# Pair stage of a bidirectional RWKV-7 encoder on one core: a new order of work between the levels of its triangular solve

**Trace summary.** One profiled execution on the slowest core, in us unless ns is written; L12 is line 12 of the kernel. 1 busy time (PEld: TensorE's weight loads), 2 busy tenths in 40 slices (PEclk: granted clock), 3 DMA queues, 4 the chain that ended last, 5 costly groups with the idle time before them and its releaser, 6 DMA issues.

```text
span 1989.7 us, 45604 instructions
## 1 busy us (share of the span) xinstructions
PE 1711.0 (86%) x20212; PEld 1347.5 (68%) x20212; DVE 892.4 (45%) x1135; ACT 716.4 (36%) x1096; POOL 609.7 (31%) x314
## 2 busy tenths in 40 slices
PE   4999668888888888778999999968787699999995
PEld 2777257777777777555777888846565478888884
DVE  3755654465455444444333441045764454444103
ACT  3332233333333332235343332224443354444221
POOL 0432232222232120142333344433111334444443
PEclk8999889999999999889999999989898899999998
DMA  7231000111110100234654233201011123323321
GB/s 298 86 124 32 27 7 8 45 30 30 46 51 9 46 26 5 76 138 190 242 224 177 85 111 102 84 31 59 26 49 37 63 64 95 95 84 109 101 86 42
DMA packets 43883, 161.12 MB, mean 81 GB/s; under 512 B 3664, under 2 KB 18256, under 8 KB 40912
## 3 DMA queue, kind: packets, MB, share of 16 engines
q1 hardware_dynamic: 43728, 158.75, 23.2%
HBM read 156.64 MB, written 2.10 MB: 80 GB/s over the span
## 4 chain that ended last, share of the span: by engine, by line
PE 76%; DVE 13%; ACT 4%; POOL 3%; issue 2%; DMA 1%; ACTq 0%; DVEq 0%; SPq 0%; POOLq 0%
PE ps L531 14%; PE ps L532 14%; PE ps L533 14%; PE ps L794 3%; PE ps L632 2%; PE ps L633 2%; PE ps L634 2%; PE ps L558 2%; PE ps L830 2%; DVE x_res L1551 2%; DVE area L1800 1%; DVE area L1895 1%; PE ps L786 1%; PE ps L812 1%; DVE area L1481 1%
## 5 line engine op out<-in xcount | busy, mean ns | idle before, releaser
L1973 POOL TENSOR_TENSOR split_w<-raw_w,split_w 128x1024 fp32r<-128x1024 f32 (+1 forms) x148 | 380.8, 2573 | 739.2 <-ACT split_w L1135 739.2
L532 PE MATMUL ps<-h_lo_pad,split_w 128*128 128x512 f32 x800 | 320.8, 401 | 0.0
L531 PE MATMUL ps<-h_hi,split_w 128*128 128x512 f32 x704 | 283.0, 402 | 18.4 <-DVE h_lo_pad L1490 18.4
L1135 ACT ACTIVATE split_w<-raw_w 128x1024 fp32r<-128x1024 f32 (+1 forms) x148 | 167.2, 1130 | 354.1 <-PE ps L533 353.9
L533 PE MATMUL ps<-h_hi,split_w 128*128 128x512 f32 x704 | 279.5, 397 | 0.0
L531 PE MATMUL ps<-ff_hi,split_w 128*128 128x512 f32 x448 | 178.7, 399 | 9.0 <-DVE h_lo_pad L1490 9.0
L531 PEld LDWEIGHTS ps<-h_hi,split_w 128*128 128x128 f32 x704 | 133.7, 190 | 69.6 <-issue 29.5
L533 PE MATMUL ps<-ff_hi,split_w 128*128 128x512 f32 x448 | 175.6, 392 | 0.0
L532 PEld LDWEIGHTS ps<-h_lo_pad,split_w 128*128 128x128 f32 x800 | 151.8, 190 | 33.7 <-issue 0.5
L1565 DVE SCALAR_TENSOR_TENSOR ffs<-ffs,fcur 128x512 f32<-128x512 f32 x44 | 82.5, 1876 | 176.5 <-ACT ffs L1168 176.5
L533 PEld LDWEIGHTS ps<-h_hi,split_w 128*128 128x128 f32 x704 | 133.0, 189 | 31.8
(11 more groups left out here) (264 smaller groups left out, 3411.2 us busy)
## 6 DMA issues: line engine op xcount, KB each, us to landing
raw_w<-in_ffn_up SPq DMA_DIRECT2D x88, 512.0 KB, 3.6
raw_w<-in_ffn_down SPq DMA_DIRECT2D x32, 704.0 KB, 4.0
late_a<-in_ada_w SPq DMA_DIRECT2D x7, 2048.0 KB, 8.3
late_b<-in_ada_w SPq DMA_DIRECT2D x7, 2048.0 KB, 9.3
o_res<-in_proj_w SPq DMA_DIRECT2D x24, 512.0 KB, 3.6
area<-in_ada_w SPq DMA_DIRECT2D x12, 1024.0 KB, 6.1
area<-in_ada_w SPq DMA_DIRECT2D x4, 2048.0 KB, 21.3
x_res<-in_xT SPq DMA_DIRECT2D x2, 2048.0 KB, 11.7
```

The source lines that it names most:

```text
L531: mm(bank, wh[:, o:o + P], hi[:, t], start=(t == 0), stop=False)
L532: mm(bank, wh[:, o:o + P], lo[:, t], start=False, stop=False)
L1135: A(split_w[:, r % 2, 0, 0:cols], raw_w[:, r, 0:cols], ACT.Copy).then_inc(w_hi, 1)
L1973: G.tensor_tensor(split_w[:, r % 2, 1, 0:cols], raw_w[:, r, 0:cols], split_w[:, r % 2, 0, 0:cols].bitcast(F32), ALU.subtract).then_inc(w_l ...
```

**Old kernel.**

| What | Value |
|---|---|
| median of 3 runs | 1997.2 us (1995.46 to 2003.59) |
| the profiled execution, its time | 1991.52 us |
| its span, first to last instruction | 1989.7 us |
| mean granted clock of PE | 0.943 of full speed |
| busy share of the span: PE, PEld | 86%, 68% |
| DVE, ACT, POOL | 45%, 36%, 31% |
| chain that ended last: PE, DVE, ACT, POOL, issue | 76%, 13%, 4%, 3%, 2% |
| instruction fetches, 16 KB each (queue 8) | 134 packets, 2.20 MB |

**Task.**

```
def step(S, inp):
    r_t, w_t, k_t, v_t, a_t, b_t = inp
    sa = jnp.einsum('bhij,bhj->bhi', S, a_t)
    S = S * w_t[:, :, None, :] + sa[..., None] * b_t[:, :, None, :] + v_t[..., None] * k_t[:, :, None, :]
    return S, jnp.einsum('bhij,bhj->bhi', S, r_t)
...
y = (_wkv_scan(r4, dec4[0], kd4[0], v4, -kk, kk * a4[0], reverse=False)
     + _wkv_scan(r4, dec4[1], kd4[1], v4, -kk, kk * a4[1], reverse=True))
...
o = (yn + bonus).reshape(Bn, T, D).astype(h.dtype) * g
```

**Modification.** Nothing is computed differently, and no instruction of PE, nor any DMA, is added or removed. In each stage:

- **First factors.** POOL keeps the identity and the second mask of direction 0. Those of direction 1 go to DVE, right behind its two first masks, under a semaphore of their own (`ident_back`).
- **PE.** `select_half(2b+1)` moves from level 0 to before `solved(p, 0)`, `group_variance` from level 0 to before the levels, `lora_decays` from behind the factors of level 1 into level 2's wait for masks, `bonus_sum` from level 3's wait to level 4's.
- **Banks.** Direction 0 of the low-rank sums goes to bank 1, direction 1 to bank 7, so that `solved` waits for one sigmoid (`evac` 4r+1, 4r+3), not two.
- **ACT.** A sigmoid, an exponential and a square root of one column into a scratch tile `warm` bring the table in ahead of time: behind level 0's copies, behind level 2's copies, and at the end of level 4. The sigmoids of the decays move from level 1 to level 2, `modulation_columns(2b+1)` ahead of the square.
- **DVE.** `rates` moves from behind level 1 to behind level 2's masks, `decays_back` from ahead of level 4's masks to behind them.

The diff, cut to what the stages do:

```diff
@@ first_factors (PE) @@
-                pe.wait_ge(ident_in, 2 * q + 1)
+                pe.wait_ge(ident_in, q + 1)
...
-                pe.wait_ge(ident_in, 2 * q + 2)
+                pe.wait_ge(ident_back, q + 1)
@@ stage (PE) @@
                 if norms_:
                     group_mean(b)
+                if 0 <= b < ADA_PAIRS:
+                    select_half(2 * b + 1)
                 if scans:
                     solved(p, 0)
                 if solves:
                     first_factors(q)
+                if norms_:
+                    group_variance(b)
                 for l in range(LEVELS):
                     if solves:
                         level_system(q, l)
                     if l == 0:
                         if scans:
                             next_state(p, 0)
-                        if norms_:
-                            group_variance(b)
-                        if 0 <= b < ADA_PAIRS:
-                            select_half(2 * b + 1)
                         if prepares:
                             key_scales(r)
                     elif l == 1:
                         if scans:
                             if prepares:
-                                pe.wait_ge(evac, 4 * r + 2)
+                                pe.wait_ge(evac, 4 * r + 1)
                             solved(p, 1)
                     elif l == 2:
                         if scans:
                             from_state(p, 2)
+                        if prepares:
+                            lora_decays(r)
                     elif l == 3:
...
-                        if prepares:
-                            bonus_sum(r)
                     else:
                         if scans:
                             solved(p, 3)
+                        if prepares:
+                            bonus_sum(r)
                     if solves:
                         level_factors(q, l)
...
                     elif l == 1:
                         if scans:
                             next_state(p, 1)
-                        if prepares:
-                            lora_decays(r)
                     elif l == 2:
                         if scans:
                             if prepares:
-                                pe.wait_ge(evac, 4 * r + 4)
+                                pe.wait_ge(evac, 4 * r + 3)
                             solved(p, 2)
@@ ACT @@
+            def load_function(f):
+
+                A(warm[:], ct[:, K_EPS:K_EPS + 1], f)
...
                     if l == 2 and scans:
                         right_sides(p, 2)
+                    if l == 2 and prepares:
+                        decays(r)
...
                     if l == 0:
+                        if prepares:
+                            load_function(ACT.Sigmoid)
                         if scans:
                             right_sides(p, 1)
                         if prepares:
                             rates(r)
-                    elif l == 1:
+                    elif l == 2:
                         if prepares:
-                            decays(r)
+                            load_function(ACT.Exp)
...
                             exponentials(r, 1)
+                            load_function(ACT.Sqrt)
@@ stage (DVE) @@
+                    dve.wait_ge(sys, 2 * q + 2)
+                    own(V.tensor_tensor(nt[:, 1], chunks(ps[:, 3, :]), eight(ct[:, K_NT + C:K_NT + 2 * C]), ALU.mult))
+                    own.wait()
+                    own(V.tensor_tensor(nt[:, 1], nt[:, 1], eight(ct[:, K_EYE:K_EYE + C]), ALU.add))
+                    own.wait()
+                    V.tensor_tensor(xc[:, 1], nt[:, 1], eight(ct[:, K_M1 + C:K_M1 + 2 * C]), ALU.mult).then_inc(ident_back, 1)
...
                     elif l == 2:
                         if norms_:
                             finish(b, 2)
+                        if prepares:
+                            rates(r)
...
                         if prepares:
+                            decays_back(r)
                             bonus(r, 1)
...
                     if l == 1:
                         if scans:
                             state(p, 1)
-                        if prepares:
-                            rates(r)
...
-                    elif l == 3:
-                        if prepares:
-                            decays_back(r)
```

More of the change, by code:

```diff
@@ L137, in encoder_trunk @@
         gbt = sb("gbt", [P, P])
+        warm = sb("warm", [P, 1])
         SLOT, PIECE, NRAW = 27 * P, D_FF // 2, 4
@@ L333, in encoder_trunk @@
         sys, sys_in, gram, gram_in = sem("sys"), sem("sys_in"), sem("gram"), sem("gram_in")
-        tr, tr_in, ident_in = sem("tr"), sem("tr_in"), sem("ident_in")
+        tr, tr_in, ident_in, ident_back = sem("tr"), sem("tr_in"), sem("ident_in"), sem("ident_back")
         side_mm, side_in = sem("side_mm"), sem("side_in")
@@ L678, in key_scales, with lora_rates @@
                        start=True, stop=True).then_inc(key_mm, 1)
-            def lora_rates(r, banks=(7, 1)):
+            def lora_rates(r, banks=(1, 7)):
                 pe.wait_ge(keyed, r + 1)
@@ L684, in lora_rates, with lora_decays @@
                     second_lora(ps[:, banks[n], :], 1, n)
-            def lora_decays(r, banks=(7, 1)):
+            def lora_decays(r, banks=(1, 7)):
                 if r:
@@ L1271, in sigmoid, with rates @@
                 A(dst, ps[:, bank, :], ACT.Sigmoid, bias=pc(col)).then_inc(evac, 1)
-            def rates(r, banks=(7, 1), first=0):
+            def rates(r, banks=(1, 7), first=0):
                 act.wait_ge(pcols, r + 1)
@@ L1279, in rates, with decays @@
                     sigmoid(4 * r + first + n + 1, t_a[n], banks[n], 2 + n)
-            def decays(r, banks=(7, 1), first=2):
+            def decays(r, banks=(1, 7), first=2):
                 act.wait_ge(pcols, r + 1)
@@ L1321, in stage @@
                     right_sides(p, 0)
+                if 0 <= b < ADA_PAIRS:
+                    modulation_columns(2 * b + 1)
                 if norms_:
@@ L1329, in stage @@
                 for l in range(LEVELS):
-                    if l == 0 and 0 <= b < ADA_PAIRS:
-                        modulation_columns(2 * b + 1)
                     if l == 0 and norms_:
@@ L1778, in stage @@
                 if solves:
-                    for n in range(NDIR):
-                        dve.wait_ge(sys, 2 * q + n + 1)
-                        msk = ct[:, K_NT + n * C:K_NT + (n + 1) * C].unsqueeze(1).broadcast_to([P, NCH, C])
-                        V.tensor_tensor(nt[:, n, :, :], chunks(ps[:, 2 + n, :]), msk, ALU.mult).then_inc(sys_in, 1)
+                    eight = lambda ap: ap.unsqueeze(1).broadcast_to([P, NCH, C])
+                    dve.wait_ge(sys, 2 * q + 1)
+                    V.tensor_tensor(nt[:, 0], chunks(ps[:, 2, :]), eight(ct[:, K_NT:K_NT + C]), ALU.mult).then_inc(sys_in, 1)
+                    dve.wait_ge(sys, 2 * q + 2)
[4 more added lines that the diff above has]
+                    V.tensor_tensor(xc[:, 1], nt[:, 1], eight(ct[:, K_M1 + C:K_M1 + 2 * C]), ALU.mult).then_inc(ident_back, 1)
                 if q == 0:
@@ L2015, in ident @@
             def ident(q):
-                for n in range(NDIR):
-                    pool.wait_ge(sys_in, 2 * q + n + 1)
-                    one = ct[:, K_EYE:K_EYE + C].unsqueeze(1).broadcast_to([P, NCH, C])
-                    own(G.tensor_tensor(nt[:, n], nt[:, n], one, ALU.add))
-                    own.wait()
-                    m1 = ct[:, K_M1 + n * C:K_M1 + (n + 1) * C].unsqueeze(1).broadcast_to([P, NCH, C])
-                    G.tensor_tensor(xc[:, 1] if n else mt[:, 0], nt[:, n], m1, ALU.mult).then_inc(ident_in, 1)
+                pool.wait_ge(sys_in, q + 1)
+                one = ct[:, K_EYE:K_EYE + C].unsqueeze(1).broadcast_to([P, NCH, C])
+                own(G.tensor_tensor(nt[:, 0], nt[:, 0], one, ALU.add))
+                own.wait()
+                m1 = ct[:, K_M1:K_M1 + C].unsqueeze(1).broadcast_to([P, NCH, C])
+                G.tensor_tensor(mt[:, 0], nt[:, 0], m1, ALU.mult).then_inc(ident_in, 1)
             def keys(r):
```

**Effect.** The kernel now needs 2.9% less time.

| | before | after |
|---|---|---|
| median | 1999.6 us (4 runs, 1995.46 to 2003.59) | 1940.2 us (4 runs, 1938.46 to 1943.13) |
| profiled execution, its time | 1991.52 us | 1938.46 us |
| its span | 1989.7 us | 1936.6 us |

The ratio is 0.9705 (95% interval 0.9679 to 0.973): faster by 3%. Run once more beside other kernels, the changed kernel gave 0.9711 (0.9697 to 0.9725).

What follows compares the result with a forecast made beforehand. PE, nearest to full, was held by waits for other engines. Waits and small stage gains 58.6 us, plus clock 12.5, less issue 25.4, gave 45.7 us gained: 1951 us on the median's scale, range 1922 to 1985.

Steps and rivals of the forecast that it cites:

- Waits: PE's idle time for other engines in stages 0 to 5: 50.6 of 54.8 us goes, 4.2 kept for handovers.
- All six: PE's waits: masks 25.5 us, sigmoids 9.7, POOL's first factors 7.0, `bonus_sum` 5.5, DVE's copy before level 0 5.3, `key_scales` 1.8.
- Clock: Stages 0 to 5, mean granted clock 0.97: without long waits PE's falls to 1.2 GHz go, 12.5 us gained.
- Issue: PE standing for nothing the profile shows, stages 0 to 5: grows from 2.2 to 27.6 us, costing 25.4.
- I take the upper one, since the rate is nearest to stage 6: Standing in stages 0 to 5: bounds 2.2 us as now, or stage 6's 4.6 in each, 27.6; took 27.6.
- which the trace does not say: PE's standing in stage 6, some 4.6 us: the prediction held that the trace does not say whether it is fetching.
- First rival: The standing belongs to stage 6's own instructions and does not grow elsewhere: gain 71 us, 1926 us; chance 0.2.
- Stage -1: Same moves in the stage before stage 0: 7 us gained, bounds 0 and 18; exponentials and `products` decide behind level 4.
- Stage 6: Prepares nothing; variance and selection leave level 0 (1.4 us) for a partly idle place: about 1 us gained.
- POOL's `keys` (1970 us): POOL's `keys` end late, delaying level 3's bonus and level 4's masks: 18 us lost, 1970 us; chance 0.18.
- PE's instructions bound it: PE stands at issue instead of waiting; stages do not shorten, only stage -1 gains 7 us: 1990 us; chance 0.07.
- DVE and POOL blocking each other: Eight two-input DVE operations each wait for a 1.27 us POOL operation: 10.2 us a stage, 2012 us; chance 0.05.

**Why the prediction was right, and which term was mis-sized.**

**Waits, 50.6 us taken, 52.6 measured** (56.0 less 3.4). All six shrank as the prediction said, and the undo runs put a price on four: DVE's work ahead of the masks 25.6, the fillers 20.5 with the bonus (11.2 and 9.3), sigmoids 9.7, POOL's factors 5.4. They do not add up to 54.8, since a wait that returns opens or hides others. No run undoes the moves of `select_half` and `group_variance`, to which the prediction put the other two waits (5.3 and 1.8 us). For the first of these one sign speaks: DVE's copy holds PE still in stages -1 and 0 (1.0 and 0.9 us), the two that have no variance to put there, and in no other up to 6.

**Clock, 12.5 taken, 11.6 measured.** Before, 27 us of PE's busy time in stages 0 to 5 lay in stretches at 1.2 GHz; now none does, and PE is busy 11.6 us less. The run with `rates` ahead shows the link: level 4's waits of 2.1 to 3.6 us back, a stretch at 1.2 GHz back in each stage.

**Issue, -25.4 taken, -12.2 measured.** This is the term that was mis-sized, and with it 13 us of the net. The step that failed is "I take the upper one, since the rate is nearest to stage 6". The rate of instructions does not set it by itself: stage 6 has an offset within the transfers that stands 5 us, other stages stand 0.8 to 3.8 at the same density, and half a transfer of shift changes which of them stand most. One stage was no measure for six. A value between the two bounds would have come nearer, which only the result tells. The sentence "which the trace does not say" was wrong: in the trace of before, four of the five pieces in stage 6 end 1.3 to 1.5 us behind a transfer's end already. By the Trainium skill, Runtime: NRT & Kernel Launch, section Instruction fetch mechanics, instructions are fetched in blocks of 16 KB, and the crossing from one to the next is mostly hidden. The trace agrees on the blocks, 88 transfers of together 1.44 MB; of these crossings some 69 are hidden, while the other 19 cost 12.8 us together. First rival (issue does not grow, 1926 us): fell by the same 12.2 us. The time, 1940.2 us, lies nearly midway between the forecast and this rival: issue did grow, by half of what was taken.

With these the sum for stages 0 to 5 closes: 52.6 + 11.6 - 12.2 = 52.0 against 51.8 measured; the rest is in gaps too short for a row.

**Stage -1, 7 taken, 4.8 measured.** As said, the string behind level 4 decides there. Masks fell from 9.1 to 5.4 us of wait and those for the bonus (2.9) and POOL (1.4) went, but the gram masks, late by DVE's `products`, now hold PE for 3.0 us (0.4 before) and issue for 0.8. The prediction had named more than 2 us a stage for gram masks as a sign of being wrong; it shows here, where there is no pair p whose work could cover them, and in none of stages 0 to 5:

```profile
PE ps L787 <- DVE area L1815: 5.4, 4, 3.1
PE ps L817 <- DVE area L1865: 3.0, 1, 3.0
...
PE ps L774 <- issue: 0.8, 1, 0.8
```

**Stage 6, 1 taken:** up to the next group mean 61.0 us before, 60.0 and 60.3 in the two profiles after. Nothing was foreseen in the last stage, where the variance came to stand ahead of the state's product; what that costs the profiles do not separate from their spread.

**The other rivals.** POOL's `keys` (1970 us): DVE's bonus product does wait for them, but in one of six stages only, by 0.17 us, and is drawn out there to 1.74 us (the middle of the six is 0.87, where it was 0.74); but level 3's copy and level 4's masks behind it are not late, since DVE then waits 1.01 us for PE:

```profile
399.18 1.74 DVE L1725 SCALAR_TENSOR_TENSOR h_pad<-area,pcur,h_pad 128x512 f32<-128x512 f32 x1 [0.17 <-POOL h_pad L2043]
...
404.44 1.29 DVE L1815 TENSOR_TENSOR area<-ps,ct 128x512 f32<-128x512 f32 x2 [1.01 <-PE ps L773]
```

That 1.01 us is what was left of the cover. "PE's instructions bound it" (1990) fell with stages of 58.2 to 62.4 us, where the prediction had said 61 to 64. DVE and POOL blocking each other (2012) happens, at the first factors (0.93 and 1.64 us), but PE waits for none of it:

```profile
368.86 0.93 DVE L1795 TENSOR_TENSOR area<-area,ct 128x512 f32<-128x512 f32 x1
369.83 1.64 DVE L1797 TENSOR_TENSOR area<-area,ct 128x512 f32<-128x512 f32 x1
```

The run with `decays_back` ahead of the masks shows that the same meeting costs its full length when it stands there. By the Trainium skill, SBUF — State Buffer, section SBUF: two separate sides, a DVE operation with two SBUF inputs and a POOL operation that reads SBUF hold a shared pair of ports by an exclusive lock, and the one that comes second is blocked until the other is done. The trace agrees: 1.58 and 1.64 us beside POOL against 0.69 alone. So engines meet there too, and not at semaphores alone.

Between the two profiles the gain was 53.1 us where 45.7 was forecast: +13.2 by issue, +2.0 by waits, -0.9 by the clock, -2.2 by stage -1, -4.5 by all that lies behind stage 5. The total came nearer than its largest term because other terms erred the other way, which is luck. The other 4 us to the forecast come from the scale: the profile of before lay 5.7 us under the median it was set against, the one after only 1.8.

**What to carry to other kernels.**

Work that the next step does not need goes behind the operation that the bottleneck engine waits for, and work of the bottleneck engine goes into the wait that is left: here undoing the first alone cost 33 us, a new meeting with POOL among them, and undoing the second alone 22; neither was enough without the other. Before a kernel is made denser, look whether its bottleneck stands for nothing that the profile shows and whether an instruction transfer has just ended there; that loss depends on where the code falls within the transfers, so it is bounded by the best and the worst stage, and not taken from one of them. In a stage that drains, an operation that was hidden behind other work may stand in the chain: its order wants a look of its own.

**What the runs showed of the hardware.**

- PE goes on 1.2 to 1.6 us behind the end of a 16 KB instruction transfer in 19 of 19 pieces (1.2 to 1.7 us in the kernels with matmuls ahead); 128 instructions ahead move all of these pieces, 256 bring 15 of them back. Why the kernel before, whose stages stood 9 us each for other engines, had only 2.2 us of it, while the one with `rates` ahead stood 4.7 us each for others and had 14.3, the runs do not settle: the place of a wait seems to count, not its length alone.
- A table load on ACT in the middle of a stage takes 1.28 us, and the next operation starts 0.02 us behind it.
- A stage's long wait costs the clock as well: with level 4's masks late by 2.1 to 3.6 us PE is granted 0.97 over six stages, without that wait 1.00, and its own time falls by 8.5 us. It is no strict rule: in the kernel before, the stage from 520.1 waited 2.8 us for the same masks and kept 1.00, while in two others PE fell to 1.2 GHz behind the wait of 0.9 us for DVE's copy as well.
